# Ten second low halves of a weight split, computed by GpSimd in place of VectorE

## The edit

For ten slots of `w_in_2`, numbers 4 to 13 of its twenty (the six of the convolution, the two of z, the two of the first gate), the second half of the low part is computed by GpSimd and no longer by VectorE. The operation, its operands and its place in the list of steps stay the same. The first halves, and both halves of all other slots, stay on VectorE. GpSimd counts its halves on a semaphore of its own, `lp`, and whoever waits for a low part (the loads and TensorE) waits for both counts.

```diff
--- before.py
+++ after.py
@@ -1076,7 +1076,7 @@
             return ctx.enter_context(nc.semaphore(name))
 
         K.S = {s: sem(s) for s in ("zero", "x0", "x1", "out0", "out1", "keep", "ta", "tb", "tc", "relb", "onehot", "scr_out", "scr_in", "raw0", "raw1", "raw2",
-                                   "hi", "lo", "slot", "pt", "rot", "nt", "xnew", "sqd", "root", "pow", "scaled", "xh", "xl", "xy", "hh", "hl",
+                                   "hi", "lo", "lp", "slot", "pt", "rot", "nt", "xnew", "sqd", "root", "pow", "scaled", "xh", "xl", "xy", "hh", "hl",
                                    "halved", "added", "cv", "tapped", "fsilu", "fmul", "v_own", "rows", "turned")}
         K.x = sb("x", [P, 2, D])
         K.XX = sb("XX", [P, 8, 2, S], F32R)
@@ -1154,6 +1154,19 @@
     return slice(m * i, m * i + m)
 
 
+def on_pool(slots, n, half):
+
+    mine = [i for i, slot in enumerate(slots) if slot[0] == "w_in_2"][4:14]
+    return half == 1 and n in mine
+
+
+def low_ready(K, n):
+
+    pool = sum(on_pool(K.slots, i, 1) for i in range(n + 1))
+    out = [(K.S["lo"], 2 * n + 2 - pool)]
+    return out + [(K.S["lp"], pool)] if pool else out
+
+
 def sync_program(K):
     sp, S, W = K.nc.sync, K.S, Gate(K.nc.sync)
 
@@ -1166,7 +1179,8 @@
         load(tt)
     for n in range(2, len(K.slots)):
         if n >= RAW:
-            W.wait_ge(S["lo"], 2 * (n - RAW) + 2)
+            for ready in low_ready(K, n - RAW):
+                W.wait_ge(*ready)
         load(n)
         if n == 7:
 
@@ -1194,6 +1208,12 @@
     def power(v, n):
         return g.tensor_tensor(v, v, K.kt["mhalf"][:, 0:n], ALU.pow)
 
+    def lo(n, half):
+        if on_pool(K.slots, n, half):
+            o = half_of(K, n, half)
+            W.wait_ge(S["hi"], 2 * n + half + 1)
+            g.tensor_tensor(K.wl[n % RING][:, o], K.raw[n % RAW][:, o], K.wh[n % RING][:, o].bitcast(F32), ALU.subtract).then_inc(S["lp"], 1)
+
     def root(m, tt):
         W.wait_ge(S["keep"], 16)
         W.wait_ge(S["root"], 2 * m + tt + 1)
@@ -1321,7 +1341,7 @@
         W.wait_ge(c.S["oe"], tt + 1)
         power(c.rsn[:, 4 * tt:4 * tt + 4], 4).then_inc(c.S["op"], 1)
 
-    share = dict(root=root, residues=residues, mixer_load=mixer_load, qk_sum=qk_sum, qk_rope=qk_rope, third_tables=third_tables, bias_load=bias_load, bias_rows=bias_rows,
+    share = dict(lo=lo, root=root, residues=residues, mixer_load=mixer_load, qk_sum=qk_sum, qk_rope=qk_rope, third_tables=third_tables, bias_load=bias_load, bias_rows=bias_rows,
                  bias_lines=bias_lines, bias_back=bias_back, sc2=sc2, bq_sum=bq_sum, z_out=z_out, dn_rows=dn_rows, dn_aq=dn_aq, dn_at=dn_at,
                  dn_tt=dn_tt, dn_first=dn_first, dn_scale=dn_scale, on_sum=on_sum)
     g.memset(K.spare, 0.0).then_inc(S["zero"], 1)
@@ -1607,6 +1627,8 @@
         return [K.bank[b] for b in sched.units[u][1]]
 
     def lo(n, half):
+        if on_pool(K.slots, n, half):
+            return
         o = half_of(K, n, half)
         W.wait_ge(S["hi"], 2 * n + half + 1)
         v.tensor_tensor(K.wl[n % RING][:, o], K.raw[n % RAW][:, o], K.wh[n % RING][:, o].bitcast(F32), ALU.subtract).then_inc(S["lo"], 1)
@@ -2080,7 +2102,8 @@
             if i == 4:
                 W.wait_ge(S["xl"], x)
             if i == 8:
-                W.wait_ge(S["lo"], 2 * n + 2)
+                for ready in low_ready(K, n):
+                    W.wait_ge(*ready)
             e = pe.matmul(o, xa[:, 4 * si + j, t], wt[:, j, :], start=i == 0 and si == 0, stop=i == 11 and si == 1, skip_group_check=True)
         e.then_inc(S["slot"], 1)
 
@@ -2246,7 +2271,8 @@
             for k in range(8):
                 e = pe.matmul(K.bank[b], h[:, k, cols], K.XX[:, k], start=k == 0, stop=False, skip_group_check=True)
         else:
-            W.wait_ge(S["lo"], 2 * n0 + 2)
+            for ready in low_ready(K, n0):
+                W.wait_ge(*ready)
             for k in range(8):
                 e = pe.matmul(K.bank[b][:, 0:SEQ], l[:, k, cols], K.XH[:, k, :], start=False, stop=k == 7, skip_group_check=True)
             read[b] = [(S["added"], f.added(i, n))]
```

## The computation

```python
h = rms_norm(x, attn_norm[l])
proj = h @ w_in[l]                      # 1024 -> qkv 1536, z 512, b 4, a 4, sq 512, sk 128, sv 128, gates 2048
dn_qkv, dn_z, dn_b, dn_a, sq, sk, sv, gate_raw = split_combined(proj)
y_dn = gated_deltanet_branch(dn_qkv, dn_z, dn_b, dn_a, dn_conv[l], ...)   # causal conv of 4 taps, silu, l2 norm, delta rule
y_swa = sliding_window_branch(sq, sk, sv, ...)
gates = jax.nn.sigmoid(gate_raw).reshape(B, S, 2, D_MODEL)
merged = gates[:, :, 0] * (y_dn @ w_branch_dn[l]) + gates[:, :, 1] * (y_swa @ w_branch_swa[l])
x = x + merged @ w_out[l]
```

## Baseline

| | |
|---|---|
| time, median of 3 runs | 1258.42 us (1258.21 to 1258.72) |
| the profiled execution's own time | 1259.61 us |
| its span | 1257.5 us |
| TensorE matmul busy | 1223.9 us (97%) |
| TensorE weight load busy | 1021.7 us (81%) |
| VectorE busy | 857.8 us (68%) |
| ScalarE busy | 706.3 us (56%) |
| GpSimd busy | 200.2 us (16%) |
| all low halves (L1612, VectorE) | 366 halves, 441.1 us, mean 1232 ns |
| all high halves (L1350, ScalarE) | 366 halves, 373.0 us, mean 1049 ns |

### Its profile

The page is one execution under the profiler, slowest core; times in us unless marked ns, Lnnn a source line. Parts: engine busy times, 40 slices in busy tenths (PEclk is TensorE's granted clock), DMA queues, the critical chain, the costliest instruction groups (busy, mean ns, idle before and its releaser), DMA issues.

```text
span 1257.5 us, 17586 instructions
## 1 busy us (share of the span) xinstructions
PE 1223.9 (97%) x6864; PEld 1021.7 (81%) x6864; DVE 857.8 (68%) x1452; ACT 706.3 (56%) x1159; POOL 200.2 (16%) x234
## 2 busy tenths in 40 slices
PE   6999999989999999999899999999989999999998
PEld 5878778766888888877688888889879877888887
DVE  5586647663797778675469887777787366765554
ACT  6545565554766656666467666576652334745442
POOL 2084306450000000161110000010045000000000
PEclk9999999999999999999999999999999999999999
DMA  7643335431365554543327555553322224465551
GB/s 268 264 167 135 134 101 190 146 104 65 109 226 201 201 189 180 181 164 101 101 98 277 209 178 184 177 205 132 134 96 72 96 89 179 166 205 189 180 198 67
DMA packets 28578, 199.94 MB, mean 159 GB/s; under 512 B 3200, under 2 KB 3216, under 8 KB 5200
## 3 DMA queue, kind: packets, MB, share of 16 engines
q1 hardware_dynamic: 27504, 194.03, 44.2%
q0 software_dynamic: 848, 4.49, 1.0%
q10 hardware_dynamic: 144, 0.30, 0.1%
HBM read 196.19 MB, written 2.62 MB: 158 GB/s over the span
## 4 chain that ended last, share of the span: by engine, by line
PE 85%; DVE 6%; ACT 4%; POOL 2%; issue 1%; DMA 1%; POOLq 0%; SPq 0%; DVEq 0%; ACTq 0%
PE ps L2084 25%; PE ps L2117 20%; PE ps L2247 17%; PE ps L2251 9%; PE ps L2332 2%; PE ps L2102 2%; DVE wl L1612 2%; POOL small L1195 2%; PE ps L2150 1%; PE ps L2175 1%; PE ps L2190 1%; PE ps L2137 1%; ACT wh L1350 1%; PE ps L2200 1%; PE ps L2192 1%
## 5 line engine op out<-in xcount | busy, mean ns | idle before, releaser
L1612 DVE TENSOR_TENSOR wl<-raw,wh 128x1024 fp32r<-128x1024 f32 (+1 forms) x366 | 441.1, 1232 | 40.3 <-ACT wh L1350 40.3
L1350 ACT ACTIVATE wh<-raw 128x1024 fp32r<-128x1024 f32 (+1 forms) x366 | 373.0, 1049 | 104.6 <-PE ps L2084 63.0
L2084 PE MATMUL ps<-wh,XX 128*128 128x512 f32 (+1 forms) x1056 | 285.3, 403 | 1.5 <-ACT XX L1366 0.8
L2247 PE MATMUL ps<-XX,wh 128*128 128x512 f32 x960 | 239.9, 392 | 0.0
L2084 PEld LDWEIGHTS ps<-wh,XX 128*128 128x128 f32 x1056 | 189.2, 190 | 39.7 <-issue 4.1
L1195 POOL TENSOR_TENSOR small<-small,keep 128x16 f32<-128x16 f32 (+2 forms) x36 | 84.5, 2347 | 785.8 <-DVE small L1625 460.5
L2247 PEld LDWEIGHTS ps<-XX,wh 128*128 128x128 f32 x960 | 174.1, 189 | 32.1
L2084 PE MATMUL ps<-wl,XX 128*128 128x512 f32 (+1 forms) x528 | 142.1, 391 | 1.8 <-DVE wl L1612 1.6
L2251 PEld LDWEIGHTS ps<-XX,wl 128*128 128x128 f32 x960 | 130.7, 190 | 11.3 <-DVE wl L1612 2.1
L2251 PE MATMUL ps<-XX,wl 128*128 128x256 f32 x960 | 134.2, 283 | 1.2 <-DVE wl L1612 1.2
L2117 PE MATMUL ps<-wh,HH 128*128 128x512 f32 x392 | 123.7, 397 | 1.5 <-ACT HH L1417 1.5
(11 more groups left out here) (225 smaller groups left out, 1339.7 us busy)
## 6 DMA issues: line engine op xcount, KB each, us to landing
raw<-in_w SPq DMA_DIRECT2D x181, 1024.0 KB, 4.9
scr<-arena POOLq DMA_DIRECT2D x1, 1536.0 KB, 9.4
raw<-in_w SPq DMA_DIRECT2D x2, 528.0 KB, 4.0
x<-in_xr SPq DMA_DIRECT2D x2, 512.0 KB, 6.5
x<-in_x SPq DMA_DIRECT2D x2, 512.0 KB, 8.1
arena<-scr POOLq DMA_DIRECT2D x1, 1024.0 KB, 11.9
out<-x SPq DMA_DIRECT2D x4, 256.0 KB, 2.4
arena<-in_c POOLq DMA_DIRECT2D x1, 908.0 KB, 5.1
```

The lines of the kernel that those rows point to most:

```text
L1350: s.activation(K.wh[n % RING][:, o], K.raw[n % RAW][:, o], ACT.Copy).then_inc(S["hi"], 1)
L1612: v.tensor_tensor(K.wl[n % RING][:, o], K.raw[n % RAW][:, o], K.wh[n % RING][:, o].bitcast(F32), ALU.subtract).then_inc(S["lo"], 1)
L2084: e = pe.matmul(o, xa[:, 4 * si + j, t], wt[:, j, :], start=i == 0 and si == 0, stop=i == 11 and si == 1, skip_group_check=True)
L2247: e = pe.matmul(K.bank[b], h[:, k, cols], K.XX[:, k], start=k == 0, stop=False, skip_group_check=True)
```

## A guess before measuring

TensorE, almost without a gap in the third mixer, was taken as the bound, with 4.9 us of waits to win; 1.7 us from waits plus 0.5 from the clock made 2.2 us less: 1256.3 us, range 1252.8 to 1259.2.

## Timing with the edit

About level: a run takes 0.36% more time than it did.

| | time, us | range, runs |
|---|---|---|
| kernel before, beside the first measurement | 1258.08 | 1257.27 to 1258.72, 6 |
| changed kernel, first measurement | 1263.04 | 1259.93 to 1263.65, 6 |
| kernel before, beside the second | 1258.30 | 1257.94 to 1259.89, 21 |
| changed kernel, second measurement | 1261.27 | 1259.59 to 1264.54, 11 |

The first ratio is 1.0036 (95% interval 1.0023 to 1.0049), the second 1.0023 (1.0015 to 1.0032). The profiled span of the first grew from 1257.5 to 1261.8 us. GpSimd's busy time rose from 200.2 to 227.6 us; VectorE's fell only from 857.8 to 854.9 us, although ten halves of about 1.2 us had left it.

A forecast was written before the change was run, and what follows sets the result against it.

The forecast's parts named there:

- A gain of 2.2 us: Forecast for the whole kernel: 1.7 us from shorter waits in the third mixer plus 0.5 us from the clock.
- the 4.9 us for which TensorE waited between 835 and 945 us: Third mixer: TensorE's total wait for other engines, nearly all that an emptier VectorE could give back.
- The size of a collision: Both engines combining SBUF tiles at once slow down: VectorE's low half 2.29 us in place of 1.2; 1.1 us given back.
- The expected gain: Chain to VectorE's scaled rows, third mixer: two low halves leave, 2.3 us possible, 1.2 to 2.3 after the collision.
- the rows' first sum: Start of the chain to VectorE's scaled rows, after unbroken work from 899.6 to about 910 us; could gain 2.3 us.
- the 1.1 us it gave back for that collision: Last moved slot, one half on each engine, ready at nearly the same moment: 1.1 us taken off the chain's gain.
- the waits at the rows: TensorE's waits for VectorE's scaled rows: that of 1.0 us goes, that of 2.5 loses up to 1.3.
- The fall of the clock at 925 us: Granted clock 0.83 over 920 to 930 us; a shorter wait might prevent it, about 2 us, one chance in four.
- The other side: GpSimd's ten halves hold VectorE's SBUF work and q and k square roots; TensorE waits 3 us more, 1261.5 us; slower 0.12.

## Afterwards

### Why the prediction was wrong

**Outcome and main cause.** A gain of 2.2 us was forecast (1256.3 us); the changed kernel took 1263.0 us in one measurement and 1261.3 in another, against 1258.1 and 1258.3 before. The main cause is GpSimd's first four halves, which run at 839 to 859 us beside a chain of short VectorE operations that TensorE needs soon. They make TensorE wait 0.7 us for the decay row of the delta rule and 1.1 us for the two q rows of the sliding-window attention. Moving the first four halves alone gave 1260.0 us, with the same new waits. Between two fixed points of TensorE's work around them it took 18.0 us in place of 15.5, as with all ten halves moved, so this stage lost 2.5 us at full clock. Moving only the last seven left the stage at 15.5 us and cost nothing (1258.3 us, ratio 0.9998).

**What the waits don't make, the clock does.** Where TensorE's granted clock never fell (a mean of 1.000), the changed kernel took 1259.65 us (three runs) and the kernel before 1258.05 (two runs), 1.6 us apart. Executions of the changed kernel with a mean under 0.999 took 1261.3 to 1264.5 us. In the profiled one of the first measurement the clock fell to 1.2 GHz right behind the new wait and cost 3.1 us. Only two falls are seen in profiles of kernels without the new wait, at 277 and 925 us, and none of 100 runs of such kernels (69 of the kernel before, 31 with other halves moved) had a mean clock under 0.997. With the wait for the decay row 18 of 44 had, 8 of the changed kernel's 17 among them. Delaying the decay row by VectorE work alone, with no low half on GpSimd, gave 1263.3 us and a fall at the same place, so a late row is sufficient. Whether the idle gap itself triggers the fall was not shown: with two matmuls in the gap 1 of 11 runs had a mean under 0.997, against 3 of 11 without them on the same chip, which are too few to tell.

**The step that failed.** The prediction took the 4.9 us for which TensorE waited between 835 and 945 us, and its sum priced only what could be taken from them. The first four halves, at 839 to 859 us, stand in it at nothing, since no wait for VectorE lay there. They cost 2.5 us. That was the wrong reading of an empty row: there was no wait, but the decay row was ready at 846.6 us and TensorE came for it at 848.2, a slack of 1.6 us. An operation of 0.16 us that is held up for 2.2 us uses up such slack. The two products of the q rows had 2.3 and 2.8 us (they ended at 853.5 and 854.8, their transposes began at 855.8 and 857.6). There GpSimd's square root began about 2.3 us later than before, because VectorE's held operation stood ahead of its input, and each product was then held for another 1.5 us (in the profile in which the clock did not fall). With the second half left on VectorE the root came in time, and the two held products alone still made waits of 0.3 and 0.7 us.

**The size of a collision.** It was taken as a slowdown of the large operations, 1.1 us for one. The traces show that a held VectorE operation ends with or just behind GpSimd's, whatever its own length: a scalar-tensor-tensor of 128x8 took 2.35 us in place of 0.16, a product of 128x512 took 2.13 in place of 0.69. The Trainium skill states this ("SBUF — State Buffer", sections "SBUF: two separate sides" and "Who interferes with whom"): a VectorE instruction with two inputs in SBUF contends with a GpSimd instruction that reads SBUF, and the later of the two is blocked until the first has ended. The trace agrees for these, and for what the page exempts: a tensor-reduce took 0.68 us beside GpSimd's z product, as elsewhere, and the convolution taps, which read PSUM and one SBUF tile (and a scalar for each partition), ran nine in 4.36 us with GpSimd's ninth half beside the first of them, and three in 1.51 us without any in the kernel before.

**The expected gain.** The prediction saw rightly that VectorE's work ahead of the rows' first sum would lose two halves (2.3 us), and that the half left on VectorE would collide with GpSimd's tenth. The term that it got wrong is the 1.1 us it gave back for that collision: the half took 3.35 us in place of 1.2, so 2.15 us went back and nothing was left: the waits at the rows were 2.5 and 0.9 us, before 2.5 and 1.0. With the last seven moved but without the tenth the kernel took 1257.2 us (ratio 0.9992, 0.9983 to 1.0000), 0.65 us less than the kernel before at equal clock. Of the 1.0 us that the rows' first sum then began earlier, half was lost again to a wait for ScalarE's silu of z. So even the part that was right was worth less than forecast. The fall of the clock at 925 us, for whose absence the prediction counted 2 us at one chance in four, was missing in three of the ten profiles, though the wait ahead of it was 2.5 us in all ten; no run shows that a shorter wait would prevent it.

**The other side.** The prediction named GpSimd's hold on VectorE's SBUF work and a late root of the q rows as the strongest way to a slower kernel, at 1261.5 us, and gave 0.12 to any slower time. That was the mechanism and near the size, though it had 3 us of waits where 1.8 us of new waits and a lower clock were measured. The root itself was delayed too, from 848 to 850.6 us, since VectorE came to the sums ahead of it only after its held operation.

**What stays open.** The times at equal clock fit the stage only roughly: with the first four halves the stage lost 2.5 us and the time 1.8, with the first three 1.55 and 2.0, with all but the second half 1.4 and 1.8. Such groups hold few runs, down to two. In the single full-clock run with the decay row late by VectorE's work the time rose by 2.3 us at a wait of 0.95 us, the least explained of them. Where the clock fell in executions without a profile isn't known.

### What to carry to other kernels

Before work moves to GpSimd, list every VectorE operation with two SBUF operands that will run beside it, and its tensor-scalars on SBUF, the tiny ones first, and look up when its reader comes for it. Slack of less than one GpSimd operation (2.4 to 3.3 us here) can turn into a wait, and more slack too where several operations of one chain are held, though the row of waits is empty before. Here the halves that cost nothing ran beside VectorE operations that read PSUM or that TensorE did not need soon; of a pair that became ready together, leaving both halves on VectorE was better than moving one.

### What the runs showed of the hardware

- A tensor-scalar of 128x8 elements with one SBUF tensor as input was held as well (2.37 us in place of 0.16).
- GpSimd made a half of 1,024 elements in 2.4 us where nothing held it and in up to 3.3 us where it ran beside VectorE.
- The granted clock is not the same in all executions of one program. After an unchanged wait of 3.0 us in the first mixer it fell at about 277 us in five of the ten profiles taken here and not in the other five.
